# A hybrid encoder layer on eight cores: longer warming, start-up transfers reordered, work moved between stages

## The chip, the cores and the metric

The kernel runs on the 8 cores of one Trainium2 chip, as one program on all cores; the cores exchange nothing. The metric is the device time of the slowest core, in microseconds, from runs without a profile. Engines: TensorE (PE, matrix products), VectorE (DVE), ScalarE (ACT), GpSimd (POOL) and SyncE (SP), whose queue issues most DMA transfers. TensorE has a clock of two levels; the profile gives the share that was granted (1.0 is 2.4 GHz, 0.5 is 1.2 GHz).

## The reference

One layer (`DEPTH = 1`): an HGRN2 token mixer and a SwiGLU channel mixer, each behind an RMS norm and with a residual, for a prompt of 2048 frames and 64 frames of a running stream, D = 1024, 8 heads.

```python
h = _rmsnorm(x, norm_mix)
q, f, i, g = jnp.split(h @ hg_w_in, ...)
fg = lb + (1 - lb) * sigmoid(f);  k = 1 - fg;  logf = log(fg)
o, state = _chunked_scan(_gla_chunk, state, (q, k, i, logf), 64)   # gated linear recurrence
o = _rmsnorm(o, out_gain)
x = x + (o * silu(g)) @ hg_w_out
gate, up = jnp.split(_rmsnorm(x, norm_ffn) @ w_gu, 2)
x = x + (silu(gate) * up) @ w_down
```

The outputs are the new rows, the recurrence states at the end of prompt and stream, and the caches of the other mixers, handed on unchanged.

## The kernel before, in words

Each core owns TB = 264 of the 2112 frames (64 of the stream, then the prompt). For the state in front of its frames it works through all frames ahead of them itself, in BLOCKS = 7 blocks of NB = 256 frames. All products are split in three: a weight or an input is written as a high part (ScalarE, `ACT.Copy` to fp32r) and a low part (VectorE, subtraction), and each product is hi x hi, hi x lo, lo x hi (`three`, lines 419 to 421). So before TensorE can use a piece of weights (128 x 1024), it must land, ScalarE must have written its high part, and then VectorE its low part.

**Order of work.** Every engine has its own list of work, written out by hand; engines meet at semaphores only. An instruction that waits holds up all behind it on its engine.

**Start-up.** SP issues the constants, forget weight piece 0 (`stage_piece`, four buffers `w_stage`), the input of block 0 in two halves (`load_first_x`), then pieces 1 to 7, among them the rows of block 0, which are needed for its norm factors (`load_frames_whole`, tiles `xt`); piece 4 waits until the low part of piece 0 is there, and so on. ScalarE splits pieces (`forget_weights_high`, line 815), squares rows (`square_frames`, line 848), takes Ln and Exp (`column_ln` and `column_exp`, lines 854 and 860), lays the factors on a diagonal (`lay_factors`, line 869). TensorE multiplies the diagonal with ones (`spread_factors`, line 437: the "spread product"), and ScalarE keeps the result (`keep_factors`, line 875, tile `rstd_pre`). Before its first real product TensorE runs WARM products of ones (line 505), which nothing reads. They stand ahead of the first forget product in its list.

**Blocks.** For J = 0 to 55 (block J // 8, weight piece J % 8) TensorE does `forget(b, m)`, 24 products into one of five banks; VectorE multiplies with `rstd_pre` (`normed`, line 1217), ScalarE takes the sigmoid, VectorE scans (`decay`, line 1227), GpSimd makes keys (`k_dec`), TensorE turns them (`turn_keys`, line 461) five forgets later. `SPREAD_AFTER` lists behind which J the spread product of each block stands. Then follow the key sums.

**Own frames.** Weight pieces now come through a ring of four (`w_raw`, `w_hi`, `w_lo`; `split_hi` line 826, `split_lo` line 1190, `after_piece(n)` calls them for piece P_Q + 4 + n). A load may go out when the low part of the piece four before it is written; a piece's high part is written when TensorE is done with the piece four before it. Forget pieces (`own_normed`, `own_gates`), query pieces (`query`, `gate_sums`), value pieces (`values_and_state`, 24 products and 8 of the state in full fp32, line 564; here the raw piece is read by TensorE, so the next load waits for TensorE too), gate pieces. Four last sums of the state are added on VectorE (`add_first_product(2, d)`, line 1295) and scaled on ScalarE (`scale_sums(2, d)`, line 956); TensorE wants them at the first value piece. After value piece 4 TensorE turns the first values (`turn_values`, line 624), for which VectorE must have written `v_own` up to 3.

**Last layer.** The out-projection ends bank by bank. For each m VectorE adds the residual (line 1600), ScalarE writes `h_hi` (line 1142) and a square, VectorE `h_lo` (line 1594). TensorE takes the first GU_FIRST = 2 gate and up pieces k by k as `h_lo` comes, then each further piece whole. The pieces P_GU + 2 and + 3 are those of `after_piece(4 * KT - 2)` and `after_piece(4 * KT - 1)`.

In the profile, h_hi, h_lo and x stand for the program's h2_hi, h2_lo and x1.

Of the kernel before, what the change touches and what calls it, by code (L numbers as in the profile page):

```python
# [24 lines left out]
KT = D // P  # L25
HEADS = 8
# [8 lines left out]
FT = FF // P  # L35

NB = 256
TILES = NB // P
PRE = (NCORES - 1) * TB - DEC
BLOCKS = -(-PRE // NB)  # L40
# [33 lines left out]
XK, XR = 4, 6  # L74
AHEAD = 3
GU_FIRST = 2
WARM = 20


def turned_after(J):  # L80
# [13 lines left out]
    return {0: "square 0", 1: "square 1", 2: "factor", 6: "row"} if b < BLOCKS - 1 else {}  # L94


SPREAD_AFTER = (3, 10, 14) + tuple(KT * b + 5 for b in range(2, BLOCKS - 1))
OWN_X_AT, PIECES_AT, OWN_NORM_AFTER = 41, 43, 46
OWN_X_LOAD = 40
OWN_LOADS = tuple(45 + r for r in range(RING))  # L100
# [56 lines left out]
def hybrid_layer(nc, x_pre, x_own, x_tok, w_all, small, state_in, y_t, state_mid, state_end,  # L157
# [256 lines left out]
    with nc.Block() as block:  # L414

        @block.tensor
        def _(pe):
# [88 lines left out]
            for J in range(KT * BLOCKS):  # L506
                b, m = divmod(J, KT)
# [267 lines left out]
            for k in range(KT):  # L775

                pe.wait_ge(h2_lo_ready, k + 1)
                for n in range(GU_FIRST):
                    if k == 0:
                        gate_up_starts(n)  # L780
                    gate_up_products(n, k)
            for n in range(GU_FIRST, 2 * FT):
                gate_up_starts(n)
                for k in range(KT):
                    gate_up_products(n, k)
                if n == 3:

                    pe.wait_ge(ssq_ready, 2 * (KT + 1))
                    pe.wait_ge(x1_ready, NORM2_BANK + 1)
                    pe.matmul(bank[NORM2_BANK][:, 0:TB], ones[:], ssq[:], start=True, stop=True).then_inc(norm_done, 1)  # L790
# [18 lines left out]
        def _(act):  # L809
            act_fn = nc.scalar.activation  # L810

            def forget_weights_high(i):

                act.wait_ge(w_staged[i % RING], 16 * (i // RING + 1))
                act_fn(wf_hi[:, i], w_stage[:, i % RING], ACT.Copy).then_inc(wf_hi_ready, 1)
# [12 lines left out]
            def after_piece(n):  # L828
                i = P_Q + RING + n
                if i < PIECES:  # L830
                    split_hi(i)
# [12 lines left out]
            def square_frames(b, i):  # L844

                t = TILES * b + i
                act.wait_ge(xt_loaded[i], 16 * (b + 1))
                act_fn(xt[:, i], xt[:, i], ACT.Square, accum_out=ssq_col[:, t:t + 1]).then_inc(frames_squared, 1)
# [28 lines left out]
            def square(nth, k, src):  # L877

                if (KT + 1) * nth + k > 1:
                    act.wait_ge(ssq_ready, (KT + 1) * nth + (k if k >= 2 else 0))  # L880
                act_fn(xsq[:, k % 2], src, ACT.Square).then_inc(xsq_ready, 1)
# [69 lines left out]
            def scale_sums(q, d):  # L951

                i, j = ((0, 1), (1, 1), (1, 0))[q]
                dt = KT // 2 * i + d
                act.wait_ge(m_summed, 8 if q < 2 else 8 + d + 1)
                act_fn(sums(d, i, j), sums(d, i, j), ACT.Copy, scale=gmix[:, dt:dt + 1]).then_inc(m_scaled, 1)
# [8 lines left out]
            for k in range(KT):  # L965
                x_high(0, k)
            forget_weights_high(1)
            square_frames(0, 0)
            forget_weights_high(2)
            square_frames(0, 1)  # L970
            column_ln(0)
            forget_weights_high(3)
# [61 lines left out]
                act_fn(by_head(f_own[:, heads]), by_head(f_own[:, heads]), ACT.Ln).then_inc(logf_ready, 1)  # L1034
            for m in range(KT - 1):
                after_piece(m)
                if m == KT - 2:
                    for d in range(KT // 2):
                        scale_sums(2, d)

            act.wait_ge(gcum_ready, HEADS)
            act_fn(by_head(qi), by_head(gcum), ACT.Exp).then_inc(e_ready, 1)
# [89 lines left out]
            after_piece(3 * KT + 1)  # L1132
            y_high(6)
            y_high(7)
            for h in range(2, HEADS - 1):
                after_piece(3 * KT + h)


            for m in range(KT):

                act.wait_ge(x1_ready, m + 1)
                act_fn(h2_hi[:, m], x1[:, m], ACT.Copy, scale=gffn[:, m:m + 1]).then_inc(h2_hi_ready, 1)
                square(1, m, x1[:, m])
            after_piece(4 * KT - 1)
            after_piece(4 * KT)

# [33 lines left out]
        def _(dve):  # L1180
# [12 lines left out]
            def after_piece(n):  # L1193
                i = P_Q + RING + n
                if i < PIECES:
                    split_lo(i)
# [196 lines left out]
            for m in range(KT):  # L1393
                own_normed(m)
                split_lo(RING + m)
                if m >= 1:
                    own_gates(m - 1)
            own_gates(KT - 1)

            def query(m):  # L1400
# [10 lines left out]
            for m in range(KT):  # L1411
                query(m)
                after_piece(m)
                if 1 <= m <= 4:
                    gate_sums(2 * m - 2)
                    gate_sums(2 * m - 1)
                if m in (5, 6):
                    for d in (2 * (m - 5), 2 * (m - 5) + 1):
                        add_first_product(2, d)
            dve.wait_ge(gcum_ready, HEADS)  # L1420
            for pair, n in enumerate((CH, LATE_CH)):
                middle = by_chunk(gcum, pair)[:, :, :, n // 2:n // 2 + 1].broadcast_to([P, HEADS, 2, n])
# [175 lines left out]
            for m in range(KT):  # L1598
                dve.wait_ge(out_done, m + 1) if m < KT - 1 else dve.wait_ge(pieces_done, done(P_OUT + KT - 1))
                nc.vector.tensor_tensor(x1[:, m], bank[m][:, 0:TB], x1[:, m], ALU.add).then_inc(x1_ready, 1)  # L1600
                if m >= 1:
                    h2_low(m - 1)
            h2_low(KT - 1)
            after_piece(4 * KT - 2)
            after_piece(4 * KT - 1)

            def product(j):
# [114 lines left out]
        @block.sync  # L1722
        def _(sp):
            def stage_piece(i):
                if i >= RING:

                    sp.wait_ge(wf_lo_ready, i - RING + 1)
                sp.dma_start(w_stage[:, i % RING], w_all[i]).then_inc(w_staged[i % RING], 16)

            def load_piece(i):  # L1730
                if i >= RING:

                    sp.wait_ge(w_lo_ready, i - RING + 1)
                if P_I <= i - RING < P_I + KT:

                    sp.wait_ge(pieces_done, done(i - RING))
                cols = piece_cols(i)
                sp.dma_start(w_raw[:, i % RING, 0:cols], w_all[i][:, 0:cols]).then_inc(w_loaded[i % RING], 16)

            def load_x(b):  # L1740

                sp.wait_ge(x_lo_ready, KT * b)
                sp.dma_start(x_raw[:], x_pre[b]).then_inc(x_loaded, 16)

            def load_frames_whole(b, i):
                if b > 0:

                    sp.wait_ge(frames_squared, TILES * (b - 1) + i + 1)
                sp.dma_start(xt[:, i], x_tok[TILES * b + i]).then_inc(xt_loaded[i], 16)

            def load_first_x(p):
                cols = slice(p * KT * NB // 2, (p + 1) * KT * NB // 2)
                sp.dma_start(x_raw[:, cols], x_pre[0][:, cols]).then_inc(x_first_loaded[p], 16)

            def load_frames(u):

                for r, s, half in raws(u):
                    if r >= XR:

                        n, t = unit(raw_user[r - XR])  # L1760
                        if n in COMBINED:
                            sp.wait_ge(frames_combined, combination(raw_user[r - XR]) + 1)
                        else:
                            sp.wait_ge(xk_lo_ready, raw_user[r - XR] + 1)
                    sp.dma_start(xk_raw[:, r % XR], x_tok[HALF_T * s + unit(u)[1]][:, half * HALF:(half + 1) * HALF]).then_inc(xk_loaded[r % XR], 16)

            sp.dma_start(consts[:], small).then_inc(consts_loaded, 16)
            stage_piece(0)
            load_first_x(0)
            load_first_x(1)  # L1770
            for i in range(1, KT):
                stage_piece(i)
                if i <= TILES:
                    load_frames_whole(0, i - 1)
            for b in range(1, BLOCKS):
                load_x(b)
                for i in range(TILES):
                    load_frames_whole(b, i)

            sp.wait_ge(wf_lo_ready, KT)  # L1780
            for u in range(UNITS):
                load_frames(u)
                if u == OWN_X_LOAD:

                    sp.wait_ge(f_done, KT * BLOCKS)
                    sp.wait_ge(kt_lo_ready, 5 * PAIRS)
                    sp.wait_ge(keys_combined, 4 * PAIRS)
                    sp.dma_start(x_own_raw[:], x_own).then_inc(x_own_loaded, 16)
                    sp.dma_start(s_in[:], state_in).then_inc(state_loaded, 16)
                if u in OWN_LOADS:  # L1790

                    sp.wait_ge(xk_lo_ready, 6 * HALF_T)
                    load_piece(OWN_LOADS.index(u))
            for i in range(RING, PIECES):
                load_piece(i)
                if i == P_OUT + KT - 1:

                    sp.wait_ge(pieces_done, done(P_G + KT - 1))
                    sp.dma_start(x1[:].rearrange("p k t -> p (k t)"), x_own).then_inc(x_again, 16)

            for m in range(KT):
                sp.wait_ge(y_ready, m + 1)
                sp.dma_start(y_t[:, m], y_out[:, m]).then_inc(y_stored, 16)
            sp.wait_ge(y_stored, 16 * KT)
# [85 lines left out]
```

## Time and profile before

| | us |
|---|---|
| median of 3 runs | 687.46 (687.44 to 687.97) |
| the profiled execution, its own time | 689.58 |
| its span, slowest core (core 6) | 687.9 |
| TensorE busy on it | 674.7 (98%) |
| VectorE, ScalarE, GpSimd busy | 458.8, 395.4, 114.7 |

The span runs from the first to the last instruction of a core; the time around it belongs to the launch. All products are pipelined, so TensorE's busy time is not its peak; what can be read are the holes in it.

### The profile page before, as it was taken

The page shows a single profiled execution, that of the slowest core. Times are in us where ns is not written, and L with a number is a line of the kernel's source. Part 1 is how long each engine was busy: PE and PEld are TensorE (multiplying, and loading weights), DVE is VectorE, ACT ScalarE, POOL GpSimd, SP SyncE. Part 2 cuts the span into 40 slices and gives each one's busy share as a digit, 9 for nine tenths or more (in the row PEclk, how much of TensorE's full clock was granted, in tenths as well). Part 3 has the DMA queues.
Part 4 walks back from the last instruction along what each step waited for, and adds up shares of the span by engine and source line. Part 5 has one row for each costly group of instructions (what it writes and reads, how often), then busy time and mean ns, then how long its engine had stood idle before and what let it go on. Part 6 is the DMA issues. An engine that isn't in the chain of part 4 may idle for free.

```text
span 687.9 us, 12792 instructions; the slowest of 8 cores (683.8 to 687.9 us)
## 1 busy us (share of the span) xinstructions
PE 674.7 (98%) x5074; PEld 645.4 (94%) x5074; DVE 458.8 (67%) x728; ACT 395.4 (57%) x695; POOL 114.7 (17%) x233
## 2 busy tenths in 40 slices
PE   7899999999999999999999999999999999999998
PEld 7899999999988888888999999999999999999998
DVE  4486866667579786779669687529756666665442
ACT  6679776866376555348585632467665444444331
POOL 1044432234330000004000000000303222221000
PEclk9999999999999999999999999999999999999999
DMA  8723433070028333575444325316567655555671
GB/s 235 247 108 87 124 123 122 3 215 2 2 72 218 108 107 97 145 237 194 127 153 123 96 89 183 127 60 198 172 185 228 181 182 182 182 174 173 185 199 34
DMA packets 31307, 97.68 MB, mean 142 GB/s; under 512 B 3744, under 2 KB 4768, under 8 KB 30176
## 3 DMA queue, kind: packets, MB, share of 16 engines
q1 hardware_dynamic: 30672, 94.76, 45.2%
q0 software_dynamic: 576, 2.10, 1.2%
q8 instruction: 40, 0.66, 0.4%
q14 instruction: 19, 0.16, 0.1%
HBM read 94.46 MB, written 3.18 MB: 142 GB/s over the span
## 4 chain that ended last, share of the span: by engine, by line
PE 82%; DVE 8%; ACT 4%; DMA 2%; issue 2%; POOL 1%; SPq 1%; DVEq 0%; ACTq 0%
PE bank L419 24%; PE bank L420 24%; PE bank L421 24%; PE bank L579 4%; DMA w_stage<-w_all 2%; DVE w_lo L1190 2%; PE bank L461 2%; PE bank L679 1%; PE bank L719 1%; PE bank L564 1%; ACT w_hi L826 1%; DVE cum L1227 1%; PE bank L702 1%; DVE gcum L1409 1%; DVE h_lo L1594 1%
## 5 line engine op out<-in xcount | busy, mean ns | idle before, releaser
L826 ACT ACTIVATE w_hi<-w_raw 128x1024 fp32r<-128x1024 f32 (+1 forms) x108 | 112.1, 1042 | 136.6 <-PE bank L421 101.3
L1190 DVE TENSOR_TENSOR w_lo<-w_raw,w_hi 128x1024 fp32r<-128x1024 f32 (+1 forms) x108 | 130.0, 1207 | 79.1 <-ACT w_hi L826 78.9
L419 PE MATMUL bank<-x_pre_hi,wf_hi 128*128 128x256 f32 x448 | 132.0, 295 | 5.7 <-DVE wf_lo L1184 3.5
L420 PE MATMUL bank<-x_pre_lo,wf_hi 128*128 128x256 f32 x448 | 126.4, 282 | 0.0
L421 PE MATMUL bank<-x_pre_hi,wf_lo 128*128 128x256 f32 x448 | 126.4, 282 | 0.0
L419 PE MATMUL bank<-h_hi,w_hi 128*128 128x264 f32 x352 | 100.7, 286 | 0.7 <-DVE w_lo L1190 0.7
L420 PE MATMUL bank<-h_lo,w_hi 128*128 128x264 f32 x352 | 99.7, 283 | 0.0
L421 PE MATMUL bank<-h_hi,w_lo 128*128 128x264 f32 x352 | 99.7, 283 | 0.0
L419 PEld LDWEIGHTS bank<-x_pre_hi,wf_hi 128*128 128x128 f32 x448 | 85.2, 190 | 6.5 <-DVE wf_lo L1184 3.9
L420 PEld LDWEIGHTS bank<-x_pre_lo,wf_hi 128*128 128x128 f32 x448 | 85.4, 191 | 0.0
L421 PEld LDWEIGHTS bank<-x_pre_hi,wf_lo 128*128 128x128 f32 x448 | 85.1, 190 | 0.0
L419 PEld LDWEIGHTS bank<-h_hi,w_hi 128*128 128x128 f32 x352 | 66.3, 188 | 1.4 <-DVE w_lo L1190 0.9
L420 PEld LDWEIGHTS bank<-h_lo,w_hi 128*128 128x128 f32 x352 | 66.3, 188 | 0.0
L421 PEld LDWEIGHTS bank<-h_hi,w_lo 128*128 128x128 f32 x352 | 66.0, 187 | 0.0
L419 PE MATMUL bank<-x_hi,w_hi 128*128 128x264 f32 x192 | 55.1, 287 | 0.0
L420 PE MATMUL bank<-x_lo,w_hi 128*128 128x264 f32 x192 | 54.4, 283 | 0.0
L421 PE MATMUL bank<-x_hi,w_lo 128*128 128x264 f32 x192 | 54.4, 283 | 0.0
L905 ACT ACTIVATE kraw<-bank,rstd_col 128x128 f32<-128x128 f32 x112 | 34.6, 359 | 34.3 <-PE bank L461 34.3
L419 PE MATMUL bank<-a_hi,w_hi 128*128 128x264 f32 x176 | 50.1, 285 | 0.0
L421 PE MATMUL bank<-a_hi,w_lo 128*128 128x264 f32 x176 | 50.0, 284 | 0.0
L420 PE MATMUL bank<-a_lo,w_hi 128*128 128x264 f32 x176 | 49.7, 282 | 0.0
L1716 POOL TENSOR_TENSOR gate_n<-gate_n,rstd 128x264 f32<-128x264 f32 x22 | 31.3, 1423 | 97.5 <-ACT gate_n L1157 97.5
(216 smaller groups left out, 1617.8 us busy)
## 6 DMA issues: line engine op xcount, KB each, us to landing
w_raw<-w_all SPq DMA_DIRECT2D x100, 512.0 KB, 3.7
xk_raw<-x_tok SPq DMA_DIRECT2D x63, 256.0 KB, 3.9
xt<-x_tok SPq DMA_DIRECT2D x14, 512.0 KB, 8.9
x_raw<-x_pre SPq DMA_DIRECT2D x6, 1024.0 KB, 7.0
w_stage<-w_all SPq DMA_DIRECT2D x8, 512.0 KB, 9.3
w_raw<-w_all SPq DMA_DIRECT2D x8, 384.0 KB, 3.1
x_own_raw<-x_own SPq DMA_DIRECT2D x1, 1056.0 KB, 8.2
x<-x_own SPq DMA_DIRECT2D x1, 1056.0 KB, 9.7
```

The source lines that it names most:

```text
L419: pe.matmul(out, sta_hi, mov_hi, start=start, stop=False, skip_group_check=loose)
L420: pe.matmul(out, sta_hi, mov_lo, start=False, stop=False, skip_group_check=loose)
L421: return pe.matmul(out, sta_lo, mov_hi, start=False, stop=stop, skip_group_check=loose)
L461: mm = pe.transpose(bank[T_BANK[J % 2]][:, tile(i)], k_dec[:, J % 4, tile(i)], ident[:])
L564: mm = pe.matmul(bank[J % OWN_BANKS][:, S_AT:S_AT + P], m_sum[:, dt, tile(m)], w_raw[:, (P_I + m) % RING, tile(dt)], start=False, stop=dt ...
L579: mm = pe.matmul(bank[G_BANK[m % 2]][:, 0:TB], lo if part == 2 else hi, x_lo[:, i] if part == 1 else x_hi[:, i], start=i == 0 and part == ...
L679: mm = pe.matmul(bank[U_BANK[c][half]][:, tile(s)], kh_tok[p0:p0 + n, g, tile(h)], v_tok[p0:p0 + n, g, tile(h)], start=True, stop=True)
L702: pe.matmul(bank[O_BANK[u]][:, i * frames:(i + 1) * frames], v_tok[0:frames, g, tile(h)], probs, start=i == 0, stop=False, skip_group_chec ...
L826: act_fn(w_hi[:, i % RING, 0:cols], w_raw[:, i % RING, 0:cols], ACT.Copy).then_inc(w_hi_ready, 1)
L905: op = act_fn(kraw[:, 1 - half, t, at:at + P], bank[T_BANK[g % 2]][:, i * P:(i + 1) * P], ACT.Copy, scale=rstd_col[:, t:t + 1])
L1190: nc.vector.tensor_tensor(w_lo[:, i % RING, 0:cols], w_raw[:, i % RING, 0:cols], w_hi[:, i % RING, 0:cols].bitcast(F32), ALU.subtract).the ...
L1716: nc.gpsimd.tensor_tensor(gate_n[:, j % 2], gate_n[:, j % 2], rstd[:], ALU.mult).then_inc(silu_normed, 1)
```

## The change

Five edits. (1) SP issues weight piece 2 ahead of the rows 0 and piece 3 ahead of the rows 1, and ScalarE splits piece 2 ahead of both squares. (2) WARM is 33 in place of 20. (3) The spread products of blocks 3 to 6 stand behind the forget with J = 22, 30, 38 and 46 in place of 21, 29, 37 and 45. (4) The four additions of the last sums go from query pieces 5 and 6 to the own forget pieces 1, 3, 5 and 7, their scalings from behind query piece 6 to query pieces 1 to 4. (5) The third gate and up piece (n = 2) is taken k by k too, three k behind the first two; ScalarE splits it after the third square, VectorE after the third `h_lo`, where both did so ahead of or behind the eight.

```diff
-WARM = 20
+GU_LAG = 3
+WARM = 33
...
-SPREAD_AFTER = (3, 10, 14) + tuple(KT * b + 5 for b in range(2, BLOCKS - 1))
+SPREAD_AFTER = (3, 10) + tuple(KT * b + 6 for b in range(1, BLOCKS - 1))
...
                     gate_up_products(n, k)
-            for n in range(GU_FIRST, 2 * FT):
+                if k == GU_LAG:
+                    gate_up_starts(GU_FIRST)
+                if k >= GU_LAG:
+                    gate_up_products(GU_FIRST, k - GU_LAG)
+            for k in range(KT - GU_LAG, KT):
+                gate_up_products(GU_FIRST, k)
+            for n in range(GU_FIRST + 1, 2 * FT):
...
             forget_weights_high(1)
+            forget_weights_high(2)
             square_frames(0, 0)
-            forget_weights_high(2)
             square_frames(0, 1)
...
                 after_piece(m)
-                if m == KT - 2:
-                    for d in range(KT // 2):
-                        scale_sums(2, d)
+                if 1 <= m <= 4:
+                    scale_sums(2, m - 1)
...
-            for h in range(2, HEADS - 1):
+            for h in range(2, HEADS - 2):
                 after_piece(3 * KT + h)
...
                 square(1, m, x1[:, m])
+                if m == 2:
+                    after_piece(4 * KT - 2)
...
                     own_gates(m - 1)
+                if m % 2 == 1:
+                    add_first_product(2, m // 2)
...
-                if m in (5, 6):
-                    for d in (2 * (m - 5), 2 * (m - 5) + 1):
-                        add_first_product(2, d)
...
                     h2_low(m - 1)
+                if m == 3:
+                    after_piece(4 * KT - 2)
             h2_low(KT - 1)
-            after_piece(4 * KT - 2)
...
                 stage_piece(i)
-                if i <= TILES:
-                    load_frames_whole(0, i - 1)
+                if 2 <= i <= TILES + 1:
+                    load_frames_whole(0, i - 2)
```

## Rows read from the trace of the kernel before

**Rows 1.** The page's head.

```profile
span 687.9 us, 12792 instructions; the slowest of 8 cores (683.8 to 687.9 us)
```

**Rows 2.** Spans and mean granted clock of two cores.

```profile
core 2: 685.8 us, clock 0.998
...
core 4: 685.5 us, clock 0.998
```

**Rows 3.** Timeline of ScalarE, core 6, start-up: start, duration, what, idle time before.

```profile
21.31 1.06 ACT L815 ACTIVATE wf_hi<-w_stage 128x1024 fp32r<-128x1024 f32 x1 [2.82 <-DMA w_stage<-w_all]
...
28.78 0.38 ACT L875 ACTIVATE rstd_pre<-bank 128x256 f32<-128x256 f32 x1 [1.64 <-PE bank L437]
```

**Rows 4.** The same of core 2.

```profile
18.27 1.06 ACT L848 ACTIVATE xt<-xt 128x1024 f32<-128x1024 f32 x1 [1.49 <-DMA xt<-x_tok]
...
19.66 1.04 ACT L815 ACTIVATE wf_hi<-w_stage 128x1024 fp32r<-128x1024 f32 x1
...
25.59 0.38 ACT L875 ACTIVATE rstd_pre<-bank 128x256 f32<-128x256 f32 x1
```

**Rows 5.** The same of core 4.

```profile
20.50 1.06 ACT L815 ACTIVATE wf_hi<-w_stage 128x1024 fp32r<-128x1024 f32 x1 [1.02 <-DMA w_stage<-w_all]
...
26.45 0.39 ACT L875 ACTIVATE rstd_pre<-bank 128x256 f32<-128x256 f32 x1
```

**Rows 6.** Timeline of TensorE, core 6: warming, first products, first turned key.

```profile
1.17 7.55 PE L505 MATMUL bank<-ones 128*128 128x128 f32 x40 [1.17 <-DVE ones L1305]
...
10.97 0.36 PE L419 MATMUL bank<-x_pre_hi,wf_hi 128*128 128x256 f32 x1 [2.25 <-DVE x_pre_lo L1205]
...
15.36 0.39 PE L419 MATMUL bank<-x_pre_hi,wf_hi 128*128 128x256 f32 x1 [1.06 <-DVE wf_lo L1184]
...
23.68 0.39 PE L419 MATMUL bank<-x_pre_hi,wf_hi 128*128 128x256 f32 x1 [2.40 <-DVE wf_lo L1184]
...
34.93 0.41 PE L461 MATMUL bank<-ident,k_dec 128*128 128x128 f32 x2 [0.34 <-POOL k_dec L1669]
```

**Rows 7.** Busy time by stretch, PEclk third from the end: core 2, then core 6.

```profile
12.00:14.00 2.00, 2.00 (x12) 2.00 (x11) 2.00 (x6) 2.00 (x6) 0.00 (x0) 0.50 1.04 377
...
24.00:26.00 2.00, 2.00 (x12) 2.00 (x11) 0.34 (x1) 1.98 (x4) 0.00 (x0) 0.55 0.19 39
```

**Rows 8.** Timeline of TensorE, core 2: the spread product behind forget 21.

```profile
84.26 0.70 PE L437 MATMUL bank<-diag,ones 128*128 128x256 f32 x2 [0.76 <-ACT diag L869]
```

**Rows 9.** Timelines of core 6, own frames up to the first turned values.

```profile
338.73 1.23 DVE L1190 TENSOR_TENSOR w_lo<-w_raw,w_hi 128x1024 fp32r<-128x1024 f32 x1 [0.48 <-ACT w_hi L826]
...
372.43 1.07 ACT L826 ACTIVATE w_hi<-w_raw 128x1024 fp32r<-128x1024 f32 x1 [1.84 <-PE bank L421]
...
375.80 1.34 ACT L956 ACTIVATE m_sum<-m_sum,consts 128x512 f32<-128x512 f32 x2 [1.07 <-DVE m_sum L1295]
...
381.39 1.22 DVE L1190 TENSOR_TENSOR w_lo<-w_raw,w_hi 128x1024 fp32r<-128x1024 f32 x1 [4.69 <-ACT w_hi L826]
...
389.37 0.33 SPq L1738 DMA_DIRECT2D w_raw<-w_all  x1
...
394.06 0.33 SPq L1738 DMA_DIRECT2D w_raw<-w_all  x1
...
397.03 2.35 DVE L1478 TENSOR_TENSOR ke<-ke,k_own 128x2112 f32<-128x2112 f32 x1
...
397.61 1.06 ACT L826 ACTIVATE w_hi<-w_raw 128x1024 fp32r<-128x1024 f32 x1 [3.17 <-DMA w_raw<-w_all]
...
399.97 0.33 PE L624 MATMUL bank<-ident,v_own 128*128 128x128 f32 x1 [1.30 <-DVE s_in L1434]
```

**Rows 10.** Timelines of core 6, the start of the last layer.

```profile
492.28 0.42 DVE L1600 TENSOR_TENSOR x<-bank,x 128x264 f32<-128x264 f32 x1
...
493.19 0.42 DVE L1600 TENSOR_TENSOR x<-bank,x 128x264 f32<-128x264 f32 x1
...
498.62 0.39 PE L419 MATMUL bank<-h_hi,w_hi 128*128 128x264 f32 x1 [0.71 <-DVE w_lo L1190]
```

## The prediction

> **What bounds the kernel now.** I read the page first: TensorE is busy nearly all of the span of 687.9 us [rows 1], so time can only come from its few waits, from its clock, or from a core that starts late. Then the spans of the cores [rows 2]: the metric is the slowest core, and the cores lie between 683.8 and 687.9 [rows 1]. Then the start-up on ScalarE and TensorE [rows 3 to 6], and the starts of all products of each core, for holes. Behind the first 85 us every core has two waits of TensorE over half a microsecond, at the same places: 1.30 us at 399.97 and 0.71 us at 498.62 [rows 9, 10].
>
> The start goes like this. Weight pieces and rows land one after the other on a full transfer path. The last rows of block 0 land at 18.27 on core 2 and are squared there, piece 3 is split at 19.66, and the factor reaches rstd_pre at 25.59 [rows 4]. That is 25.59 - 18.27 = 7.32 us of ScalarE work in a row (square, Ln, piece 3, table, Exp, two diagonals, piece 4, table). On core 6 piece 3 landed only at 21.31 and rstd_pre came at 28.78 [rows 3]. The first turned key follows 34.93 - 28.78 = 6.15 us later [rows 3, 6], on the other cores too. From there each core needs the same time, so a later rstd_pre is a later end, one for one.
>
> The profiled execution took 689.58 us with a span of 687.9, so 1.68 us lie around it. The median of the runs, 687.46, is 2.1 us below it. Less 1.68 this leaves 685.8 for the slowest core of those runs: core 2's span [rows 2]. So I take core 6's late landing for an accident of the profiled execution, and make the sum for cores 2 and 4.
>
> **1, two weight pieces ahead of the rows.** SP issues piece 2 before rows 0 and piece 3 before rows 1; nothing else on its queue moves, and what lies in front of piece 4 is the same bytes. Rows 1 take the place in which piece 3 stood. ScalarE splits piece 2 before both squares, but piece 3 is still behind both squares and the Ln. So piece 3 lands one transfer earlier and nobody can use it, while the rows, which start the 7.32 us chain, land one transfer later. On core 4 piece 3 was split at 20.50 after a wait for its transfer; rows landing then give rstd_pre at 20.50 + 7.32 = 27.82 instead of 26.45, +1.37 [rows 4, 5]. On core 2 the rows land at the latest at 19.66: 26.98 instead of 25.59, +1.39 at most. TensorE's side agrees: piece 3's high part starts 1.4 us after the landing (square and Ln, 19.66 - 18.27 [rows 4]), its low part is there 2.4 us after that (23.68 - 21.31 [rows 3, 6]), at 24.3 on core 4; 24 products and the spread product later it is 27.8 again. I take **+1.3 us**; bounds 0 (rows land no later) and +2.4 (with a clock fall, rival B).
>
> **2, 33 warming products.** Twenty take 7.55 us [rows 6], 0.38 each with part of them on a cold clock. Thirteen more take between 13 x 0.19 = 2.5 (twice that speed) and 4.9 us, and start at 8.7: they end between 11.2 and 13.6, where the first real product now starts at 10.97 [rows 6]. That group is fed by the x split until about 14, then TensorE waits 1.06 us for piece 1 [rows 6]: a late start of half a microsecond disappears in it. The gain is the clock: on core 2 it was 0.50 from 12 to 14, after the idle stretch behind the warming products [rows 7]. But the wait for piece 1 and now the longer one for piece 3 swallow what full clock gives. **0**; bounds -0.4 and +0.4.
>
> **3, spread products one later.** The product for block 2 stays behind forget 14; those of blocks 3 to 6 go from 21, 29, 37, 45 to 22, 30, 38, 46. On core 2 TensorE waits 0.76 us for the diagonal at forget 21 [rows 8], 0.9 with its restart; on core 4 there is no such wait. One forget is 2.9 us, more than the wait, so it goes. ScalarE keeps rstd_pre in slot 6, behind a sigmoid of the same forget, and it is wanted two forgets later: no new wait. **-0.9** on core 2, **0** on cores 4 and 6; these are the bounds too.
>
> **4, four additions moved.** They stood between queries 5 to 7 on VectorE, and four scalings on ScalarE waited for them: ScalarE was done with piece 6 at 372.43 + 1.07 = 373.5, but with the scalings only at 375.80 + 1.34 = 377.14 [rows 9]. Behind them queue the Exp table, exp(qi) and piece 7, and on VectorE the 4.69 us wait at 381.39 [rows 9]. Without them this chain starts 3.6 us earlier. What is late next: the transfers. Loads leave at 389.37 and 394.06, the latter lands at 397.61, 3.55 us later [rows 9]. The one of 389.37 so lands at 392.9; then high part 1.06, low part 1.22, and from the multiply of ke to TensorE's turning of the values 399.97 - 397.03 = 2.94 [rows 9]: 398.1. TensorE is there at 399.97 - 1.30 = 398.7, so by 0.5 us the whole wait goes, and 0.16 of restart with it: **-1.46**; bounds -0.9 (load 1.1 us late) and -1.5. In the new place VectorE waits 0.48 us for ScalarE before each low part [rows 9]; an addition of 0.6 us in each second iteration lies in that, and the scalings lie in the 1.84 us that ScalarE waits for TensorE at every piece [rows 9]. Cost 0; without that cover 4 x 0.6 us.
>
> **5, third piece interleaved.** Six products per k take 6 x 0.121 = 0.73 us (0.121 = 2.90/24, from ScalarE's period of 1.06 + 1.84 per piece [rows 9]). VectorE delivers an h_lo each 493.19 - 492.28 = 0.91 us [rows 10]. So from k = 4 TensorE runs at VectorE's pace (four times 0.18) and then waits 0.71 for the third piece's low part [rows 10]: 1.4 us and a restart. Now that piece's split stands among the h's. VectorE is free for it at 492.1, ScalarE has the high part (1.06 behind the third square) at about 492.6, VectorE splits until 493.8, then x 4 and h_lo 3: ready at 494.7 instead of 493.2. TensorE, out of work at 493.3, waits 1.4 us there. Then nine products per k, 1.09 us, cover the 0.91 pace: five times 1.09 and three rests of 0.36 from 494.8 end at 501.3. Before, the third piece ended at 498.62 + 2.90 = 501.5. With 0.2 us from the first h_hi, which no longer stands behind that piece's high part, I take **-0.4**; bounds 0 and -1.6 (no wait at all). The fourth piece's low part is ready about 500, before 501.3.
>
> **The sum.** Core 4: 685.5 + 1.37 - 1.46 - 0.4 = 685.0. Core 2: 685.8 + 1.3 - 0.9 - 1.46 - 0.4 = 684.3. Core 4 is then the slowest: 685.0 + 1.68 = 686.7; as cores trade places from run to run, **686.6 us**. Against the profiled execution's own time the same terms on core 6 give 689.58 + 1.4 - 1.86 = 689.1.
>
> **Rivals.**
> A, the rows land no later. For it: core 2 shows no wait at 19.66 [rows 4], so a landing as early as before is not excluded there. Against it: wherever a core waited, the landings came in the order of issue. Then term 1 is 0: 685.3. The Trainium skill (DMA: Bandwidth & Descriptors, Two DMAs through the same engine are not ordered) says that nothing orders transfers across the 16 engines. By that rule A could well be the outcome; the landings of this trace don't bear it out.
> B, slower: one core's last rows land as late as piece 3 did on core 6, at 21.31. TensorE then idles from 21.3 to 25.1; behind its wait of 2.40 us the clock was 0.55 [rows 6, 7], so the next group again runs at half. Core 6 would have 687.9 + 1.4 - 1.86 = 687.4, up to 688.4 with more of the clock lost: 689.1 to 690.1. It decides from a landing at about 21; below that core 4's case holds. For it: one core of eight did it. Against: none of the three runs was above 687.97.
> C, the last layer gives nothing, because both splits slow each other: 687.0.
> D, the additions give half, because the load lands over a microsecond later: 687.3.
>
> **How the numbers follow.** Forecast 0.45 (686.6, own range 686.0 to 687.2), A 0.22 (685.3), B 0.12 (689.5), C 0.10 (687.0), D 0.11 (687.3). 0.2% is 1.4 us, about what a measurement of this kernel can tell from none: faster means below 686.1, slower above 688.8. Below 686.1 lie A and a third of the forecast, where the slowest core is one like core 2: 0.38. Above 688.8 lies most of B: 0.10. The rest is 0.52. The range leaves out a tenth at each end: 685.0 to 688.8.
>
> **What would show it.** Term 1: ScalarE squares rows 1 at 18.6 to 20.5 with a wait for their transfer, rstd_pre comes at 26 to 28 and the first turned key 6.15 later; wrong if rstd_pre stays between 24.8 and 26.5. Term 2: no granted clock of 0.5 near 12 to 15. Term 3: no wait at the fourth spread product on any core. Term 4: no wait before the first turning of v_own. Term 5: a hole of about 1.4 us before the fourth k of the last layer, none before the next piece. Most of all the forecast fails if the rows don't land later.

## The result: 0.3% slower, and the profile after

The changed kernel took 690.07 us in the median, against 687.93 for the kernel before beside it; the ratio is 1.0032, 95% interval [1.0017, 1.0047], so some 2.1 us more where 686.6 was forecast, which is too near to the kernel before to tell from it. Its undisturbed executions lie between 688.73 and 691.71. Some executions of both kernels ran with a disturbed clock on part of the cores; the two medians are over all executions, but the ratio leaves these out, and so do the means over cores below, which are over groups of four cores without it.

The profiled execution took 689.52, with a span of 687.6 on core 5. First the spans and clocks of four of its cores, which answer to [rows 2]:

```profile
core 0: 686.5 us, clock 0.998
...
core 2: 685.9 us, clock 0.997
...
core 4: 683.8 us, clock 1.000
core 5: 687.6 us, clock 0.998
```

The better cores are faster than core 4 was (685.5 in [rows 2]), but cores 0, 2 and 5 are at 685.9 or more. These three, and no other core, show a clock below 1.000. What core 5 did stands in its timeline of ScalarE (start, duration, what, idle time before), which answers to [rows 3 to 5]:

```profile
21.33 1.06 ACT L855 ACTIVATE xt<-xt 128x1024 f32<-128x1024 f32 x1 [4.22 <-DMA xt<-x_tok]
...
22.71 1.04 ACT L822 ACTIVATE wf_hi<-w_stage 128x1024 fp32r<-128x1024 f32 x1
...
30.16 0.38 ACT L882 ACTIVATE rstd_pre<-bank 128x256 f32<-128x256 f32 x1 [1.65 <-PE bank L438]
```

ScalarE waits 4.22 us for the rows 1, squares them at 21.33, and piece 3, long there, is split behind that, at 22.71. TensorE of the same core, for [rows 6]:

```profile
1.16 9.62 PE L506 MATMUL bank<-ones 128*128 128x128 f32 x66 [1.16 <-DVE ones L1313]
11.43 0.36 PE L420 MATMUL bank<-x_pre_hi,wf_hi 128*128 128x256 f32 x1 [0.64 <-DVE x_pre_lo L1213]
...
15.82 0.39 PE L420 MATMUL bank<-x_pre_hi,wf_hi 128*128 128x256 f32 x1 [1.06 <-DVE wf_lo L1192]
...
25.06 0.39 PE L420 MATMUL bank<-x_pre_hi,wf_hi 128*128 128x256 f32 x1 [3.29 <-DVE wf_lo L1192]
```

And its busy time by stretch, the clock third from the end, for [rows 7]:

```profile
12.00:14.00 2.00, 2.00 (x18) 2.00 (x17) 2.00 (x6) 2.00 (x5) 0.00 (x0) 1.00 1.05 342
...
24.00:26.00 2.00, 0.94 (x7) 0.94 (x8) 1.01 (x1) 1.89 (x5) 0.00 (x0) 0.96 0.01 4
26.00:28.00 2.00, 2.00 (x11) 2.00 (x11) 0.96 (x1) 1.98 (x3) 0.00 (x0) 0.50 0.15 45
```

The half clock behind the warming is gone (1.00 from 12 to 14, where core 2 had 0.50). It has come back at a worse place: TensorE stands idle for 3.29 us in front of piece 3, and from 25.84 to 29.26 it runs at 1.2 GHz through the products that everything waits for. Cores 0 and 2 show the same from 25.09 and from 23.03.

The places of parts 3 to 5, in TensorE's timeline of core 4, for [rows 8 to 10]:

```profile
87.10 0.70 PE L438 MATMUL bank<-diag,ones 128*128 128x256 f32 x2
...
396.13 1.47 PE L625 MATMUL bank<-ident,v_own 128*128 128x128 f32 x12
...
490.98 0.39 PE L420 MATMUL bank<-h_hi,w_hi 128*128 128x264 f32 x1 [1.38 <-DVE h_lo L1601]
```

There is no wait at the spread product, none before the turning of the values (1.30 in [rows 9]), and in the last layer there is one wait of 1.38 us in place of [rows 10]'s 0.71 and the small ones ahead of it.

A core's span has two stretches in which the kernels differ, split at the first turned key. From the first turned key to the end a core took 652.8 us before (up to 654.3 on cores 1, 2 and 7); it takes 651.2 to 651.5 now, on all eight. The first turned key itself stood at 31.9 us in the mean of eight cores, with 34.93 as the latest, and stands at 33.5 now, with 36.32. The later parts gained 1.5 us and the start lost more, above all on the slowest core, and that one is the metric. (The two profiled executions themselves took nearly the same, 689.52 and 689.58: the one of the kernel before had core 6 at 687.9, higher than most of its timed executions. So the difference is read from the many timed executions below.)

### The profile page after: what moved, and what is told of

It is laid out like the page before. It is cut to its first block, busy times and chain, and to the rows that moved or that the text cites. A ratio compares the mean times of both kernels' runs of the same rounds, so it can differ in the third digit from the quotient of the medians.

```text
span 687.6 us, 12844 instructions; the slowest of 8 cores (683.4 to 687.6 us)
## 1 busy us (share of the span) xinstructions
PE 675.9 (98%) x5100; PEld 647.2 (94%) x5100; DVE 459.1 (67%) x728; ACT 395.0 (57%) x695; POOL 115.5 (17%) x233
## 4 chain that ended last, share of the span: by engine, by line
PE 89%; DVE 3%; ACT 2%; DMA 2%; SPq 1%; issue 1%; POOL 1%; DVEq 0%
PE bank L420 26%; PE bank L421 26%; PE bank L422 26%; PE bank L580 4%; PE bank L565 2%; DMA xt<-x_tok 2%; PE bank L462 2%; PE bank L680 1%; PE bank L720 1%; DVE wf_lo L1192 1%; DVE cum L1235 1%; PE bank L703 1%; SPq L1736 1%; PE bank L689 1%; DVE x_pre_lo L1213 1%
## 5 line engine op out<-in xcount | busy, mean ns | idle before, releaser
L912 ACT ACTIVATE kraw<-bank,rstd_col 128x128 f32<-128x128 f32 x112 | 34.5, 358 | 33.2 <-PE bank L462 33.2
```

What stands on the lines that cost most here:

```text
L912: op = act_fn(kraw[:, 1 - half, t, at:at + P], bank[T_BANK[g % 2]][:, i * P:(i + 1) * P], ACT.Copy, scale=rstd_col[:, t:t + 1])
```

## The experiments

All are variants of the two kernels. "Core mean" is the mean span over all undisturbed groups of cores of a run, with its standard error; "slowest of four" is the mean of the slowest core of each group. The kernel before has 683.84 +- 0.08, 683.84 +- 0.05 and 683.76 +- 0.10 in the three batches (108, 208 and 76 cores), slowest of four 684.8 in each; the changed kernel 685.31 +- 0.18 and 687.07 (76 cores).

| kernel | parts | core mean | slowest of four | ratio |
|---|---|---|---|---|
| e2_loads_alone | 1 | 685.37 +- 0.11 | 686.50 | 1.0015 [0.9995, 1.0036] |
| e6_warm_alone | 2 | 684.33 +- 0.12 | 685.50 | 1.0023 [1.0009, 1.0037] |
| e5_start_alone | 1, 2 | 686.10 +- 0.18 | 687.66 | 1.0045 [1.0029, 1.0062] |
| e11_late_parts | 3, 4, 5 | 682.27 +- 0.13 | 683.17 | (one time: 685.61) |
| e1_loads_back | 2, 3, 4, 5 | 682.58 +- 0.12 | 683.64 | 0.9983 [0.9964, 1.0002] |
| e3_warm20 | 1, 3, 4, 5 | 683.77 +- 0.17 | 684.79 | (one time: 686.28) |
| e10_warm20_again | 1, 3, 4, 5 | 684.04 +- 0.20 | 685.29 | (one time: 688.83) |
| e7_lag5 | 2, 3, 4, 5 moved | 683.10 +- 0.11 | 684.25 | 0.9991 [0.9979, 1.0002] |
| e9_fill_wait | all, wait filled | 684.26 +- 0.12 | 685.28 | 1.0001 [0.9978, 1.0023] |

**e1_loads_back** undoes part 1.

```diff
-                if 2 <= i <= TILES + 1:
-                    load_frames_whole(0, i - 2)
+                if i <= TILES:
+                    load_frames_whole(0, i - 1)
...
             forget_weights_high(1)
-            forget_weights_high(2)
             square_frames(0, 0)
+            forget_weights_high(2)
             square_frames(0, 1)
```

> The changed kernel with edit 1 undone (rows 0 and 1 and the split of piece 2 where they were); edits 2 to 5 stay. Theory T (the start-up order costs the time): rstd_pre back at 24.8 to 26.5 on most cores, from the first turned key to the end 651.3 us as in the changed kernel (652.8 before), so the slowest core some 1.5 us under that of the kernel before: ratio 0.998, about 686.4. Theory W (the longer warming or another of edits 2 to 5 costs it): it stays above the kernel before, ratio about 1.003.

Measured: 0.9983, first turned keys at 30.6 to 32.8, no fall of the clock behind 20 us, 651.3 us behind the keys, as theory T has it. The interval of the ratio just includes no difference, but the core mean is 1.26 us below that of the kernel before in the same batch. So without part 1 the changed kernel loses nothing, and the loss of the change needs part 1.

**e2_loads_alone** is part 1 on the kernel before (the same lines the other way).

> The kernel before with edit 1 alone. Theory T: rstd_pre at 26 to 28 and on a core or two beyond 28 with a clock fall behind the wait for piece 3; the slowest core 3 to 4 us later than before: ratio 1.005, about 691.4. Theory W: ratio 1.000 to 1.002.

Measured: 1.0015; the interval includes no difference, but the core mean is up by 1.53, as rows 1 squared at 18.0 to 19.2 say. That is part 1's forecast of 1.3. But 1.0015 is only half of 1.0032, and parts 3 to 5, which gain, are not in it.

**e3_warm20** gave one time only, and **e10_warm20_again** is the same kernel:

```diff
-WARM = 33
+WARM = 20
```

> The changed kernel with 20 warming products. Theory T: as the changed kernel, ratio 1.003 to the kernel before, clock 0.5 back near 12 to 15 on several cores; with forget 0 at half clock the idle time before piece 3 is no longer, so no gain and no loss over 0.5 us. Theory W: the loss goes, ratio 1.000 or less.

> The changed kernel with 20 warming products in place of 33 (the kernel of the run with 20 warming products, which left one usable time). Theory T: ratio 0.999 to 1.0005; the clock is 0.5 near 11 to 15 us, hardly ever between 20 and 30 us. Rival L (the load order alone makes the loss, the warming products have no part in it): 1.003, as the changed kernel.

Measured: one time each, and so no ratio. The core means, 683.77 and 684.04, are 1.3 to 1.5 us below the changed kernel's, with the loads as in it. On none of their 16 profiled cores does the clock fall between 20 and 30 us. The warming products, costed at nothing, carry more than a microsecond here. e3's theory T, that they don't matter, was wrong; how much they cost in the time of the slowest core these two runs don't show (e10's one time, 688.83, is as high as one of the changed kernel's).

**e6_warm_alone** is part 2 on the kernel before, **e5_start_alone** parts 1 and 2.

> The kernel before with 33 warming products in place of 20 and nothing else. Theory T: no granted clock of 0.5 between 11 and 15 us, TensorE waits longer before piece 3 by about what the half clock took before (0.5 to 1 us), the rows are where they were, first turned keys at a mean of 31.3 with rstd_pre at 24.8 to 26.6 on most cores, ratio 0.999 to 1.001. Rival W (the warming products cost by themselves, as a clock that falls later or as transfers that land later): keys at a mean of 32.5 or more, ratio 1.002 or more. Rival G (full clock is worth what it says): keys at a mean of 30.5, ratio 0.998 or less.

> The kernel before with parts 1 and 2 of the change together (two weight pieces ahead of the rows, 33 warming products) and nothing else. Theory T (the two parts work together: with full clock from the start TensorE is through with pieces 0 to 2 earlier, the rows and so piece 3's split come later, and the wait between is long enough for the clock to fall on some cores): start of the changed kernel as it was, so first turned keys 32.1 to 36.3 us with a mean of 33 or more, the granted clock 0.5 somewhere between 23 and 30 us on at least one core, from the first turned key to the end 652.8 us, ratio 1.0045 to 1.006. Rival L (only the load order costs, the warming products nothing): as the run with the load order alone, keys 31.4 to 32.7 with a mean of 32.0, no clock of 0.5 behind 20 us, ratio 1.0015.

Measured: e6 1.0023, so 33 products cost something by themselves too; the core mean is up by 0.49 and the slowest of four by 0.75. Its profiled execution doesn't show why: keys at a mean of 30.9, no fall. In the timed ones 4 of 84 cores have a fall, which explains 0.07 of the 0.49. The expectation, no difference, was wrong, and so was its rival W, which had the keys at 32.5 or later.

A part of this loss lies outside the spans. In 42 undisturbed executions of kernels with 20 warming products the time is 1.67 to 1.79 us above the longest span; in 44 of kernels with 33 it is 1.67 to 3.25 above it, and over 1.85 in 21 of them. In the mean that is 2.05 in place of 1.72, and 2.19 in e6: of e6's 1.6 us, 0.5 lie there. What the 33 products do to that rest, no run here shows.

e5: 1.0045, keys from 31.9 to 34.5, a fall on four of eight cores. As theory T has it, the keys have a mean of 33.2, and 652.8 to 653.0 us follow them on seven cores (654.0 on core 0). Less the 1.57 us that e11 gives for parts 3 to 5 (0.0023), its 1.0045 is 1.0022, inside the interval of the changed kernel.

e5 and e2 have a pair of cores that shows the mechanism. Core 1 of e2, ScalarE:

```profile
19.50 1.04 ACT L815 ACTIVATE wf_hi<-w_stage 128x1024 fp32r<-128x1024 f32 x1
...
25.40 0.38 ACT L875 ACTIVATE rstd_pre<-bank 128x256 f32<-128x256 f32 x1
```

Its TensorE and its stretches:

```profile
21.85 0.39 PE L419 MATMUL bank<-x_pre_hi,wf_hi 128*128 128x256 f32 x1 [2.23 <-DVE wf_lo L1184]
```

```profile
24.00:26.00 2.00, 2.00 (x18) 1.85 (x17) 1.14 (x2) 1.90 (x4) 0.00 (x0) 1.00 1.03 430
```

Core 1 of e5, the same three views:

```profile
19.54 1.04 ACT L815 ACTIVATE wf_hi<-w_stage 128x1024 fp32r<-128x1024 f32 x1
...
27.00 0.39 ACT L875 ACTIVATE rstd_pre<-bank 128x256 f32<-128x256 f32 x1 [1.65 <-PE bank L437]
```

```profile
21.89 0.39 PE L419 MATMUL bank<-x_pre_hi,wf_hi 128*128 128x256 f32 x1 [1.74 <-DVE wf_lo L1184]
```

```profile
22.00:24.00 2.00, 2.00 (x13) 2.00 (x14) 0.13 (x1) 1.89 (x5) 0.00 (x0) 0.73 0.51 104
24.00:26.00 2.00, 2.00 (x12) 2.00 (x11) 1.10 (x1) 1.34 (x2) 0.00 (x0) 0.50 1.03 420
```

Piece 3 is split at the same time, and rstd_pre comes 27.00 - 25.40 = 1.6 us later, for the clock alone: 12 products in two microseconds in place of 18.

This holds for all cores. In the twelve kernels in which ScalarE splits piece 3 behind the square of rows 1, the first turned key comes 12.05 to 12.12 us behind that split on 73 of the 87 profiled cores without a fall (12.98 at most), and 13.4 to 13.6 on the nine with one. So the start is told by two numbers: when piece 3 is split, and whether the clock falls, which costs **1.5 us**:

| loads, warming | cores | split of piece 3 | falls | first turned key |
|---|---|---|---|---|
| as before, 20 (before, e11) | 16 | 19.2 | 1 | 31.5 |
| as before, 33 (e1, e6, e7) | 24 | 19.0 | 0 | 31.1 |
| new, 20 (e2, e3, e10) | 24 | 19.9 | 0 | 32.0 |
| new, 33 (changed, e5, e8) | 24 | 20.5 | 8 | 33.1 |

Only new loads and 33 products together make falls in number. The timed executions say the same: with 33 products a mean clock of 0.998 or less means a fall behind the warming, and 33 of 76 cores of the changed kernel and 23 of 68 of e5 have it, against 10 of 232 in e1, e6 and e7. (With 20 products the half clock behind the warming shows in the same figure, so falls can't be counted so.) The 33 products let TensorE run at full clock and be out of work before piece 3, which part 1 has made later: its wait there is 1.2 us in the mean of the third line and 1.8 us in the fourth.

**e9_fill_wait** takes the fall away and leaves the rest of the change.

```diff
                 forget(b, m)
+                if J == 2:
+                    for i in range(8):
+                        pe.matmul(bank[T_BANK[0]][:, 0:P], ones[:], ones[:], start=True, stop=True)
                 if J in SPREAD_AFTER:
```

> The changed kernel with eight products of the warming kind (two matmuls of 0.11 us each, 1.8 us in all at full clock) behind the third forget, in front of TensorE's wait for piece 3; nothing is computed with them. Theory T (a part of the loss is the clock that falls behind that wait, 1.5 us on each core that it hits, about four cores in ten, and so nearly always on the slowest one): waits of 0 to 1.8 us are left there, no granted clock of 0.5 between 20 and 30 us on cores whose piece 3 is split before 21.5 us, first turned key 12.1 us behind that split on them, ratio 1.000 to 1.002 in place of 1.0032. Rival F (the fall has another cause, or the landings alone set the slowest core): falls as often as before, 13.6 us on some cores, ratio 1.003 or more. Rival D (the added products stand in the way of piece 3): 12.4 us or more on cores whose piece 3 comes early.

Its core 4 has rows 1 later than all but one core of the changed kernel (21.33 on core 5); ScalarE, then TensorE, then one of its stretches:

```profile
20.66 1.06 ACT L858 ACTIVATE xt<-xt 128x1024 f32<-128x1024 f32 x1 [4.14 <-DMA xt<-x_tok]
...
22.05 1.04 ACT L825 ACTIVATE wf_hi<-w_stage 128x1024 fp32r<-128x1024 f32 x1
...
27.97 0.39 ACT L885 ACTIVATE rstd_pre<-bank 128x256 f32<-128x256 f32 x1
```

```profile
21.22 1.95 PE L512 MATMUL bank<-ones 128*128 128x128 f32 x16
...
24.40 0.39 PE L420 MATMUL bank<-x_pre_hi,wf_hi 128*128 128x256 f32 x1 [1.23 <-DVE wf_lo L1195]
```

```profile
26.00:28.00 2.00, 2.00 (x17) 1.88 (x17) 1.23 (x1) 1.86 (x4) 0.00 (x0) 1.00 0.68 180
```

Sixteen matmuls of no use, a wait of 1.23 us left, full clock, and rstd_pre 27.97 - 22.05 = 5.92 behind the split, where core 5 of the changed kernel needed 30.16 - 22.71 = 7.45. Over all, a lower clock on 3 of 64 cores in place of 33 of 76; the core mean falls by 1.05, the slowest of four by 1.8, and the ratio is 1.0001. This is the experiment that decides: without the falls the slowest of four loses 1.8 of the 2.3 us by which it stood above the kernel before. It still stands 2.1 above e11, which has the late parts alone: so the falls are nearly half of what the start costs there; the rest is not taken apart, but the later rows and the added products are in it. Of the 1.05 on the core mean, 33 falls of 1.5 us on 76 cores are 0.65. On cores with an early piece 3 the added products stand in its way by up to 0.9 us (12.98 in place of 12.08), as rival D says, and the gain is larger than that.

**e4_piece3_first** uses what part 1 loads earlier, and **e12_piece3_first_warm20** has 20 warming products as well.

```diff
             square_frames(0, 0)
-            square_frames(0, 1)
-            column_ln(0)
             forget_weights_high(3)
+            square_frames(0, 1)
+            column_ln(0)
```

> The changed kernel with the split of piece 3 moved on ScalarE ahead of the second square, so that the piece is used as soon as it lands. Theory T, in two parts: if the clock fall is the dear part, TensorE finds piece 3 at about 20 to 21 us, no core falls to half clock near 24, and the slowest core is 1 to 2.5 us faster than in the changed kernel (ratio to before 1.000); if only the late rows count, rstd_pre comes at rows landing + 6.3 us at best, 1 us earlier. A rival, that the wait for piece 3 is harmless, expects the ratio to stay at 1.003.

> The changed kernel with 20 warming products, and with ScalarE splitting piece 3 between the squares of rows 0 and rows 1, so that the piece that is loaded earlier is used earlier. Theory T: no wait of TensorE before piece 3, 0.5 to 1.5 us before piece 4 behind the spread product, first turned keys at a mean of 31.2 us, ratio 0.9970 to 0.9980, about as good as the kernel before with parts 3 to 5. Rival (the rows' later landing still sets the start, through Ln, Exp and the spread product): keys at a mean of 32 or more, ratio 0.999 or more.

Measured: e4 686.34 and 686.98, keys at a mean of 31.4 (30.9 in e12); core means 682.61 +- 0.15 (e4) and 682.45 +- 0.14 (e12, no time). Two lines of e4's core 4, ScalarE:

```profile
16.30 1.06 ACT L822 ACTIVATE wf_hi<-w_stage 128x1024 fp32r<-128x1024 f32 x1 [0.23 <-DMA w_stage<-w_all]
...
18.83 1.06 ACT L855 ACTIVATE xt<-xt 128x1024 f32<-128x1024 f32 x1 [1.46 <-DMA xt<-x_tok]
```

Piece 3 was there at 16.30 while ScalarE, in the changed kernel, would have stood waiting for rows. With the split in this place the new load order costs nothing that shows in the core means against e1 and e11. Two things are against e4. Its two times are 2.7 and 3.0 us above the longest span, so they hardly show the 1.2 us that the cores gained on the kernel before. And on core 0 the clock fell all the same, behind the wait for piece 4:

```profile
25.36 0.39 PE L420 MATMUL bank<-x_pre_hi,wf_hi 128*128 128x256 f32 x1 [1.51 <-DVE wf_lo L1192]
```

```profile
26.00:28.00 2.00, 2.00 (x13) 2.00 (x13) 1.58 (x3) 2.00 (x3) 0.00 (x0) 0.60 0.96 295
```

There its first turned key came 7.18 us behind rstd_pre in place of 6.13, but the core's end was no later (682.8).

**e11_late_parts** is parts 3 to 5 on the kernel before.

> The kernel before with parts 3, 4 and 5 alone (spread products one forget later, the four additions moved, third piece interleaved); loads and 20 warming products as before. Theory T: 651.3 us from the first turned key to the end on all cores in place of 652.8 to 654.3, first turned keys as before, ratio 0.9975 (0.9970 to 0.9982). Rival (the start gives back what the later parts gain): 0.999 or more.

```profile
core 4: 683.9 us, clock 0.998
core 5: 681.8 us, clock 1.000
core 6: 681.1 us, clock 1.000
```

These are three of its spans. The core mean is 1.57 us below the kernel before (1.49 against the same batch), 651.2 to 651.4 us from key to end, and the one time is 685.61, against 687.3 to 687.6 beside it. It has the lowest core mean of all kernels run, with e12, e1 and e4 within 0.35, and by it beats the kernel before and the changed one; with one time there is no ratio to hold against the expected 0.9975.

**e8_third_piece_back** undoes part 5, **e7_lag5** moves it (on e1).

```diff
-GU_LAG = 3
+GU_LAG = 5
...
-                if m == 2:
+                if m == 4:
                     after_piece(4 * KT - 2)
...
-                if m == 3:
+                if m == 5:
                     after_piece(4 * KT - 2)
```

> The changed kernel with part 5 undone: the third piece of the last layer is split behind the h's and its products come behind the second piece's, as before; parts 1 to 4 stay. From the first turning of v_own to the end it was 287.8 before and 287.7 in the changed kernel. Theory N (part 5 gained nothing to speak of, the hole only moved): 287.75 to 287.85 here, and from the first turned key to the first turning of v_own 363.6, to the end 651.4. Rival (part 5 gained its forecast 0.4, hidden by another loss of part 4): 288.0 or more here, 651.7 or more to the end.

> The kernel with the loads put back, and in the last layer the third piece's products begin five k behind the others in place of three, with its split between the sixth and seventh h on VectorE in place of between the fourth and fifth (on ScalarE one earlier each). Theory P (VectorE's pace of 0.91 us for each h is the bound there, and the split of 1.2 us only tears the hole where it stands; later it finds TensorE with more to do): holes in the first 26 us of the last layer of 0.9 to 1.2 us in place of 1.65, from the first turning of v_own to the end 287.0 to 287.3 in place of 287.7, ratio 0.9975. Rival Q (the products wait anyway, for the same VectorE): holes of 1.6 us or more, 287.7 or more, ratio 0.9983 or above.

Measured: from the first turning of v_own to the end 287.71 to 287.79 for e8, 287.65 to 287.88 for the changed kernel. Part 5 gains nothing (e8 has one time, 688.16, and 651.3 to 651.4 from key to end). e7 takes 288.0 to 288.2 on six cores (on the two others the end comes 1.6 us later still, behind the last product), and its first 190 products of the last layer 25.44 in place of 25.12: worse, and theory P is wrong. Its core mean is 0.5 above e1's. TensorE in the last layer, core 1 of e8:

```profile
494.78 0.39 PE L419 MATMUL bank<-h_hi,w_hi 128*128 128x264 f32 x1 [0.71 <-DVE w_lo L1189]
```

and core 1 of e7:

```profile
490.40 0.39 PE L420 MATMUL bank<-h_hi,w_hi 128*128 128x264 f32 x1 [1.57 <-DVE h_lo L1601]
```

A wait of 0.71 behind four small ones, or one of 1.38, or one of 1.57: wherever VectorE's split of 1.2 us stands, TensorE pays for it once.

## Why the prediction was wrong

What failed is the step on the warming products, with the sum over it: "the wait for piece 1 and now the longer one for piece 3 swallow what full clock gives", 0 with bounds of 0.4. The longer wait does swallow the gain, and then the clock falls in it. The prediction had this fall as rival B, with the place and nearly the price (a core at 21 us or later, 689.1 to 690.1; measured 690.07), at a chance of 0.12, because one core of eight had shown it and the cores were taken to stay as they were. It left out that part 2 makes TensorE arrive earlier at the wait and part 1 makes the wait end later, so that the fall no longer needs an accident. By its measure ("decides from a landing at about 21") core 1 of e5 was safe, with rows 1 squared at 18.16; its clock fell. So did that of cores 0 and 2 of the changed kernel, with rows 1 at 20.27 and 19.69. That rival B's price came so near is in part luck: it was made from one late core, and here three were hit.

**1, loads: right in kind and size.** Forecast +1.3, bounds 0 and 2.4; alone it is +1.53 on the core mean and 1.0015 in time. Rows 1 were squared at 18.64 to 21.33, and the split of piece 3 follows 1.4 us behind, as argued. Rival A (rows no later) is ruled out.

**2, warming: wrong.** Forecast 0. Alone +0.49 on the core mean and 1.0023; on top of part 1 +0.73, the falls included. What it says of 12 to 15 us came true. The warming ends at 10.8 on core 5, ahead of the 11.2 to 13.6 forecast: thirteen more products took 9.62 - 7.55 = 2.1 us, and the lower bound was 2.5.

**3, spread products: right.** The waits there, which cost three cores 0.7 to 1.5 us (1.0 on core 2, forecast 0.9), are gone, at most 0.3 is left on core 4, and all eight cores now need the same time behind the first key.

**4, additions: right.** Forecast -1.46. From the first turned key to the first turning of v_own it was 365.04 on core 4 and 363.57 on the best cores of the changed kernel: -1.47. The wait of 1.30 is gone with its restart, and nothing came in its place.

**5, third piece: the mechanism right, the size off.** The wait of 1.4 us before the fourth k was forecast and is there, 1.38. But the gain of 0.4 is 0.05: the first 190 products of the layer take 25.12 in place of 25.17. This is rival C's case.

**The slowest core.** The sum was made for cores 2 and 4, with core 6's late piece called "an accident of the profiled execution". In the undisturbed timed executions the slowest core stands 1.4 us above the mean of its eight in the kernel before (34 executions), 2.0 in e5 and 2.7 in the changed one. Parts 3 to 5 lower the mean by 1.6; the start raises it by 2.3 (e5) to 3.0 (the changed kernel against e11), and the slowest by another 0.6 to 1.3.

**Open.** The parts, added one by one, give 1.53 + 0.49 - 1.57 = 0.45 us on the core mean; e5 less the late parts gives 0.7; the changed kernel itself has 1.47, with an error of 0.2 and from another batch. Nor does the core mean alone show that parts 1 and 2 work together: e5 has 2.26, e2 and e6 together 2.02, and the difference is no larger than its error. What shows it are the falls, and e9. And with new loads and 33 products piece 3 is split at 20.5 in place of 19.9, without any instruction between the two that would say why: rows 1 themselves land later. The traces narrow this down. Piece 3, the transfer ahead of them, lands at 16.9 us in the mean with 20 and with 33 products; rows 1 land 1.6 us behind it with 20 (32 cores, 2.15 at most) and 2.1 with 33 (40 cores, more than 2.2 on 15 of them, 3.86 on core 5 of the changed kernel). So it is this one transfer that takes longer. Whether TensorE's work slows it, or something else in these few executions, no run here tells.

## What to carry to other kernels

A wait is not priced by its length alone. Where one edit lets TensorE come earlier to a wait and another lets the wait end later, look at the clock behind it, and cost both edits together. With eight cores and the slowest as the metric, a thing that one core in eight shows in one profile is a normal case: ask of each edit whether it makes that case more frequent, before the mean is worked out. And an earlier transfer is worth what its consumer's place in the queue lets it be: piece 3 came earlier and stood behind the rows that had been put behind it.

## What the runs showed of the hardware

The fall of the clock doesn't go by the length of the one wait alone. Between the third and fourth forget, 15 waits of 1.7 to 3.3 us were seen in these kernels; nine were followed by a half clock, among them the one of 1.74 above, and six were not, among them the one of 2.23. Of the shorter ones there none was, but the one of 1.51 in e4, a piece later, was. On eight of the nine cores the fall comes after the products have started again, by up to 1.3 us (25.84 on core 5, whose products start at 25.06); on core 2 of the changed kernel it comes 0.4 us before (23.03 and 23.43). So it is the work behind the wait that pays. The Trainium skill (TensorE: Matmul & The Clock Gate, Why this matters for your kernels) advises against long idle gaps between bursts of products. e9's fill of products without use is that advice, and its 1.0001 beside 1.0032 agrees with it; but most of the nine waits that a fall followed here, the one of 1.74 us among them, were shorter than the gaps that the row warns of, and there the runs decide.

Part 5's single wait has this risk too. In e12, cores 3 and 5, it was 1.6 us long in place of 1.38, and the clock fell behind it; core 3, the wait and two stretches in the last layer:

```profile
490.24 0.39 PE L420 MATMUL bank<-h_hi,w_hi 128*128 128x264 f32 x1 [1.60 <-DVE h_lo L1601]
```

```profile
490.00:492.00 2.00, 1.76 (x11) 1.76 (x12) 2.00 (x6) 1.94 (x6) 1.27 (x2) 0.76 0.64 215
492.00:494.00 2.00, 2.00 (x11) 2.00 (x11) 1.62 (x3) 1.92 (x4) 1.71 (x3) 0.50 0.12 47
```

From the turning of v_own to the end these two took 289.8 and 289.6 in place of 287.7. No other profiled core with part 5 as in the change showed it, and none of e7's eight, whose wait is 1.57.
